# Expert weights loaded as one 16 KB run a partition, token gather and row transposes by strided columns

**Profiler page.** How to read it: one execution, slowest core, us unless ns; L and a number is a source line. 1 busy time by engine, 2 the same in 40 slices (tenths; PEclk the granted TensorE clock), 3 DMA queues, 4 the chain that set the end, 5 groups by cost and what they waited for, 6 DMA issues and landing times.

```text
span 2888.6 us, 31397 instructions
## 1 busy us (share of the span) xinstructions
PE 2523.9 (87%) x11208; PEld 1445.3 (50%) x11208; DVE 961.3 (33%) x2017; ACT 569.6 (20%) x1191; POOL 601.6 (21%) x523
## 2 busy tenths in 40 slices
PE   5989888889989999999578989898999899999994
PEld 3555555554455544445235555555544544444542
DVE  3455555553240010000245454545433310000012
ACT  1423232321000100000323333323210100000003
POOL 1535353530000000000125353535200000000001
PEclk9999998989989999999789999999999899999997
DMA  6011110124247999999531101000153389999993
GB/s 192 30 55 33 54 41 29 43 80 175 105 157 279 378 378 381 388 388 388 188 121 55 55 33 55 33 33 33 69 196 123 118 324 377 369 385 388 389 388 141
DMA packets 315230, 537.55 MB, mean 186 GB/s; under 512 B 42144, under 2 KB 85920, under 8 KB 314144
## 3 DMA queue, kind: packets, MB, share of 16 engines
q1 hardware_dynamic: 309984, 528.39, 51.2%
q0 software_dynamic: 5184, 8.40, 0.8%
HBM read 509.49 MB, written 37.75 MB: 189 GB/s over the span
## 4 chain that ended last, share of the span: by engine, by line
PE 78%; DVE 13%; issue 3%; ACT 3%; SPq 1%; DMA 0%; DVEq 0%; POOL 0%; ACTq 0%; another core or an unknown queue 0%; POOLq 0%
PE psum L914 24%; PE psum L905 9%; PE psum L676 6%; PE psum L825 6%; PE psum L705 5%; PE psum L712 4%; PE psum L840 4%; PE psum L729 4%; DVE sb L1350 3%; PE psum L775 2%; PE psum L630 2%; PE psum L821 2%; PE psum L741 2%; PE psum L624 2%; PE psum L722 2%
## 5 line engine op out<-in xcount | busy, mean ns | idle before, releaser
L914 PE MATMUL psum<-sb 128*64 128x512 f32 x3072 | 702.2, 614 | 56.7 <-ACT sb L958 27.9
L958 ACT COPY sb<-psum 128x512 f32<-128x512 f32 (+7 forms) x478 | 218.3, 491 | 1388.5 <-PE psum L905 283.6
L914 PEld LDWEIGHTS psum<-sb 128*64 128x64 f32 x3072 | 254.4, 141 | 461.7 <-issue 461.7
L705 PE MATMUL psum<-sb 128*128 128x512 f32 x768 | 349.4, 601 | 0.0
L905 PE MATMUL psum<-sb 128*128 128x128 f32 x2176 | 255.6, 279 | 0.0
L905 PEld LDWEIGHTS psum<-sb 128*128 128x128 f32 x2176 | 250.1, 195 | 0.0
L1694 POOL DMA_INDIRECT y_moe<-sb,row_y x32 | 30.9, 966 | 1046.4 <-DVE sb L1533 1046.4
L705 PEld LDWEIGHTS psum<-sb 128*128 128x128 f32 x768 | 141.2, 190 | 191.9 <-issue 191.9
L676 PE MATMUL psum<-sb 128*128 x1024 | 174.4, 326 | 0.0
L825 PE MATMUL psum<-sb 128*128 128x512 f32 x384 | 167.9, 593 | 1.3 <-DVE sb L1384 1.3
L1526 DVE TENSOR_TENSOR sb<-sb,psum 128x512 f32<-128x512 f32 x32 | 22.0, 687 | 436.5 <-PE psum L914 436.5
(11 more groups left out here) (278 smaller groups left out, 2848.4 us busy)
## 6 DMA issues: line engine op xcount, KB each, us to landing
sb<-in_moe_w_gate SPq DMA_DIRECT2D x64, 2048.0 KB, 13.7
sb<-in_moe_w_up SPq DMA_DIRECT2D x64, 2048.0 KB, 18.8
sb<-in_moe_w_down SPq DMA_DIRECT2D x128, 1024.0 KB, 14.5
sb<-in_w_in SPq DMA_DIRECT2D x16, 1536.0 KB, 6.5
sb<-in_w_in SPq DMA_DIRECT2D x24, 512.0 KB, 6.6
gates_d<-sb SPq DMA_DIRECT2D x48, 256.0 KB, 2.0
sb<-gates_d SPq DMA_DIRECT2D x6, 2048.0 KB, 14.4
sb<-in_ssm_w_glu SPq DMA_DIRECT2D x8, 1024.0 KB, 8.3
```

The lines of the kernel that those rows point to most:

```text
L705: mm = pe.matmul(psum[:, b, :], w_gate[:, k, j * P:(j + 1) * P], xT[:, k, :], start=(k == 0), stop=(k == KD - 1))
L914: mm = pe.matmul(psum[half, ebank[stage], :], lhs[:, k, half], w[i][:, k, cols], start=(k == 0), stop=(k == chunks - 1))
L958: copy = lambda o, i: act.copy(o, i)
```

**Old kernel.**

| | us |
|---|---|
| median of 3 runs | 2891.69 (2890.26 to 2892.98) |
| span of the profiled execution | 2888.6 |
| TensorE matmul busy | 2523.9 (87%) |
| TensorE weight load busy | 1445.3 (50%) |
| VectorE / ScalarE / GpSimd busy | 961.3 / 569.6 / 601.6 |
| largest line on the chain that ended last | L914, expert products, 24% |
| second line on it | L905, token gather, 9% |
| mean granted TensorE clock | 0.926 |

**Reference program.**

```
xb = x_pad[row_tok].reshape(n_blocks, MOE_BLOCK, D)
def expert_block(args):
    xi, e = args
    hdn = jax.nn.silu(xi @ w_gate[e]) * (xi @ w_up[e])   # w_gate, w_up: 1024 x 512
    return hdn @ w_down[e]                               # w_down: 512 x 1024
yb = lax.map(expert_block, (xb, block_e)).reshape(R, D)
y = jnp.zeros((T + 1, D), jnp.float32).at[row_tok].add(yb * row_w[:, None])[:T]
```

**Modification.** The partition p of an expert's gate and up matrices now holds rows 8p to 8p+7, and of the down matrix rows 4p to 4p+3, in each case 16 KB of consecutive memory in one run. Before, partition p held rows p, p+128, p+256 and so on, each in a run of 2 KB (the down matrix in halves of 2 KB). To match, the k-th piece of the gather takes every eighth column of x_tok beginning with k (a step of 32 bytes), and the j-th transpose every fourth column of hidden beginning with j (16 bytes). The down matrices of a pair are loaded in two transfers of 2 MB after y1, where there were four of 1 MB after y0 and y1, and y0 waits for both.

```diff
     b_gate_flat = t_in["b_gate"].rearrange("l a b -> l (a b)")
     tok3 = lambda d: d.rearrange("(t p) d -> p t d", p=P)
     rows = lambda d: d.rearrange("(k p) n -> p k n", p=P)
+    runs = lambda d: d.rearrange("(p k) n -> p k n", p=P)
     bcast = lambda d: d.partition_broadcast(P)
     S3 = lambda v, *shape: v.to_broadcast(list(shape))
 
...
             def expert_loads(w, names, q):
 
                 for i in range(2):
-                    sp.dma_start(w[i], rows(t_in[names[0]][l][2 * q + i])).then_inc(names[1][i], 16)
-
-            def down_loads(n, q):
-
-                half = slice(n * BANK, (n + 1) * BANK)
-                for i in range(2):
-                    sp.dma_start(e_down[i][:, :, half], rows(t_in["moe_w_down"][l][2 * q + i])[:, :, half]).then_inc(ed_in[n], 16)
-
-            w_gates, w_ups = ("moe_w_gate", eg_in), ("moe_w_up", eu_in)
+                    sp.dma_start(w[i], runs(t_in[names[0]][l][2 * q + i])).then_inc(names[1][i], 16)
+
+            w_gates, w_ups, w_downs = ("moe_w_gate", eg_in), ("moe_w_up", eu_in), ("moe_w_down", ed_in)
 
             expert_loads(e_gate, w_gates, 0)
             expert_loads(e_up, w_ups, 0)
             filled(sp, 3, "tail", 1)
-            for n in range(2):
-                down_loads(n, 0)
+            expert_loads(e_down, w_downs, 0)
             host(sp, "moe", [go["layer"], go["passed"], go["pass"], range(front_first, front_last + 1)])
             most_chosen = sp.value_load(most[0:1, 0:1], min_val=0, max_val=SEQ)
 
...
                     expert_loads(e_gate, w_gates, q)
                     sp.wait_ge(efull["up"], q)
                     expert_loads(e_up, w_ups, q)
-                    for n in range(2):
-                        sp.wait_ge(efull[f"y{n}"], q)
-                        down_loads(n, q)
+                    sp.wait_ge(efull["y1"], q)
+                    expert_loads(e_down, w_downs, q)
                 host(sp, "passed", [range(pass_first, pass_last + 1), go["pass"]], start=False)
                 for b in STAGES:
                     sp.sem_inc(efree[b], 1)
...
                     with sp.If(most_chosen > ps * SLOTS):
                         expert_loads(e_gate, w_gates, 0)
                         expert_loads(e_up, w_ups, 0)
-                        for n in range(2):
-                            down_loads(n, 0)
+                        expert_loads(e_down, w_downs, 0)
                         host(sp, "pass", [go["passed"]])
                         experts_pass()
                     sp.sem_inc(tick, 1)
...
                         for j in range(4):
                             k = 4 * i + j
                             for t in range(TT):
-                                mm = pe.matmul(bank(stage)[:, j * P:(j + 1) * P], x_tok[:, t, k * P:(k + 1) * P],
+                                mm = pe.matmul(bank(stage)[:, j * P:(j + 1) * P], x_tok[:, t, k::KD],
                                                sel[par][:, t].rearrange("p a b -> p (a b)"), start=(t == 0), stop=(t == TT - 1))
                         mm.then_inc(efull[stage], 1)
 
...
                         pe.wait_ge(he_ready, q + 1)
                         pe.wait_ge(efree["h"], q + 1)
                         for j in range(KF):
-                            mm = pe.transpose(bank("h")[:, j * P:(j + 1) * P], hidden[:, j * P:(j + 1) * P], ident)
+                            mm = pe.transpose(bank("h")[:, j * P:(j + 1) * P], hidden[:, j::KF], ident)
                         mm.then_inc(efull["h"], 1)
                         pe.wait_ge(efree["h"], q + 2)
+                        for i in range(2):
+                            pe.wait_ge(ed_in[i], q * 16 + 16)
                         for n in range(2):
-                            pe.wait_ge(ed_in[n], q * 32 + 32)
                             pe.wait_ge(efree[f"y{n}"], q + 1)
                             product(f"y{n}", hiddenT, KF, e_down, slice(n * BANK, (n + 1) * BANK))
                         dispatch(q + 1, 1 - par)
```

**Forecast.** TensorE was taken to set the pace in the expert stage. With 0 us for DMA, 88 us for the strided gather and some 5 us for transposes, the sum was +93 us, about 2985 us, range 2886 to 3035 us.

**After the run.** Run time went up by 8.7%.

The changed kernel takes 3143.95 us (3143.0 to 3146.1, 4 runs) against 2892.03 us before (2890.26 to 2892.98, 4 runs): 1.0869 times as long, 95% interval 1.0856 to 1.0882, thus 252 us more. The forecast was 2985 us.

A forecast was written before the change was run, and what follows sets the result against it.

The forecast's parts named there:

- Nothing from the transfers: Expert stage: the whole DMA side was put at 0 us, since no piece of the chain waits for a matrix.
- longer runs: Expert-stage matrix loads: reading longer consecutive pieces of memory can save TensorE nothing, 0 us.
- the single down load: Down matrices: one load in place of two saves nothing; issuing it behind y1 (4.4 us) still leaves over 5 us.
- The distance: Expert-stage loads land 13.6 to 18.6 us after issue; their buffers are read again only some 20 us or more after it.
- the length of a down product: Down products: 8.78 us, half of which (4.4 us) was the delay of issuing the down load behind y1.
- The mechanism of the loss: Token gather: strided reading takes twice as long, 58 ns more per load, 126 us over 2176 loads, 70% showing: 88 us.
- the wholly doubled slot: Gather: each load's slot of 113 ns doubles entirely, +246 us; held unlikely, no separate chance given.
- Transposes: Transposes of hidden in the expert stage: 128 of them add up to 58 ns each, some 5 us.

**Why the prediction was wrong.**

**Main cause.** The loss of 252 us comes from the step of 32 bytes by which the token gather reads its weights. The gather of a pair, 64 weight loads, went from 7.25 to 15.32 us, and it stands on the chain that ended last. With only this stride put into the kernel before, the time was 3146.6 us, 254 us more; with only this stride taken out of the changed kernel, 2859.8 us, 284 us less. The two differ because the rest of the change brings 33 us beside a contiguous gather and only 3 us beside the strided one (3146.6 us, one run, against 3143.95 us), where the lower clock falls on other products. In an account by the trace, 32 gathers times 8.08 us make 259 us, and the first gather of each layer adds 12 us more (10.2 to 15.3 and 8.7 to 15.4 us).

**Nothing from the transfers: right for this change about longer runs, wrong about the single down load.** The prediction gave the whole DMA side 0 us, since each load lands well before its buffer is read. The gate loads landed after 9.6 instead of 13.6 us, in the expert stage, and it was worth nothing, since no matmul waited for one. In the old row order, with short runs, the kernel with the down matrices in one load took 2858.9 us, as fast as with the long runs and a contiguous gather, 2859.8 us (there with 3 us for strided transposes). The distance was smaller than the landing times suggest, though. In the kernel before the 16 DMA engines were busy throughout the expert stage (share 1.04, 380 GB/s between 900 and 1038 us); at the 391 GB/s of a gather the 12.6 MB of a pair take 32.2 us by my estimate, and a pair took TensorE 32.5 to 34.3 us. With the pairs at 32.4 us and still short runs, TensorE did wait for a down load in 4 of 32 pairs, for 0.2 to 0.7 us beyond the usual 0.67 us of idle time, and with 16 KB runs in none.

The single load brought 34 us against the 2893.5 us of before, by another road than transfers: the idle time ahead of the first down product fell from 0.24 to 0.04 us (32 times, 6 us), and the lower clock no longer fell on the down products. In the kernel before TensorE is idle but for the transposes for 2.4 us after the up product, and 17 of the 32 down products took 8.78 instead of 7.09 us, 1.69 us more each, 29 us in all. In the one shown here the granted clock averaged 0.56 over the first 3.79 us, thus mostly the lower of its two levels, 1.2 instead of 2.4 GHz:

```profile
core 0: us, PE busy (x) PEld busy (x) DVE busy (x) ACT busy (x) POOL busy (x), PEclk, DMA share, GB/s
...
960.51:964.30 3.79, 3.79 (x10) 1.39 (x12) 0.00 (x0) 0.00 (x0) 0.00 (x0) 0.56 1.02 375
964.30:969.28 4.98, 4.98 (x25) 1.78 (x21) 0.00 (x0) 0.58 (x1) 0.00 (x0) 1.00 1.05 395
```

The counts show it too: 10 matmul instructions in 3.79 us at 0.56, 25 in 4.98 us at full clock. The prediction read 8.78 us as the length of a down product, though 16 matmuls at the pace of the gate and up products (13.97 us for 32) make 6.99 us. That is the sign that was missed.

**The mechanism of the loss: right, its size three times too small.** The prediction took the time to read 128 columns as 58 ns, from the difference of two isolated loads, doubled it, and let 70% of that show: 88 us for the gather. In the stream each load took 113 ns before and 239 ns after, so 126 ns more instead of 58, and all of it shows. The failed step is the sizing of this term: the difference of isolated loads (140 ns for 128 columns, 111 ns for 64) is not the cost of reading in the stream, and there was no slack in which to hide. The gather had no idle time between its loads, and its slot of 113 ns was close to the 122 ns that loads with matmuls of only 2 columns took. The prediction had these numbers, and it named the wholly doubled slot (+246 us) only to call it unlikely. A slot 2.1 times as long is what happened, and the gathers took 271 us more.

**It is the reading that sets the pace, not the clock.** The strided gather takes 15.33 us beside 0 GB/s with a mean granted clock of 0.81, and 15.32 us beside 409 GB/s at full clock, where the contiguous one lengthens from 7.25 to 10.16 us at 0.71. The lower clock that fell into these strided gathers therefore cost nothing.

**Transposes: right.** Their step is 16 bytes, and four of them went from 0.67 to 0.76 us, 3 us in all; 5 us were forecast.

**The account.** Gathers +259 and +12 us, transposes +3 us, idle time -6 us. The lower clock left the down products (17 times 1.69 us, -29 us) and fell on 9 of the 32 gate and up stretches, which now take about 15.6 instead of 13.97 us (+15 us; in the one that begins at 1047.95 us the granted clock was 0.51 over the first 3.45 us). That makes +254 us, and 252 were measured.

**How the cost goes with the step.** With columns 8 bytes apart the gather took 7.65 us and the kernel 2873.9 us, with 16 bytes 15.04 us and 3137.8 us. The Trainium skill says in "SBUF — State Buffer", under Specifications (TRN2), that SBUF has lines of 16 bytes and needs at least two hits in a line for full bandwidth. The runs agree with this: at 8 bytes two float32 values fall into one line and the gather costs 0.4 us more, at 16 bytes one value does and it costs 7.8 us more. The same page, in the note under "Door 1: The DMA port swizzle", allows a free stride of 4 float32; the measurement decides against it, as 4 float32 are the 16 bytes that cost nearly everything.

**What stays open.** Why the lower clock falls on one down product and not on the next isn't shown. The idle time ahead of it doesn't decide it alone: with 0.24 us each time, 17 of 32 were slow in the kernel before, and only 6 of 32 when nothing but the gather was strided; in the kernel with short runs and a single down load the product after 1.34 us without a matmul was slow and those after 0.90, 0.93 and 1.02 us were not, while the slow one of the kernel before shown above had only 0.87 us ahead of it. The run that was to shorten the idle time by moving the waits left it at 0.24 us, so the shorter idle time wasn't tried by itself either.

**What to carry to other kernels.**

A layout that makes transfers longer-run pays nothing where no product waits for a transfer (but look at the busy share of the DMA engines too: where it is full, as here before the change, little is missing for a product to wait), and the step that it forces on TensorE's weights can double a stretch of short matmuls; two neighbouring float32 values for each 16 bytes (a step of 8 bytes) cost little here, a step of 16 bytes nearly as much as 32. Before giving a stretch of weight loads some slack, look whether the load stream has idle time at all: 64 loads without any, at 113 ns each, had nothing to hide behind. And compare the pace of equal products with each other in the chain: 8.78 against 7.09 us for the same work was a lower clock, and a change of one wait and its load brought 34 us beside a contiguous gather, but only 3 us beside the strided one. So what removes such a stretch in one kernel is measured again in the next.

**What the runs showed of the hardware that was not expected.**

- The price of a strided weight read is a jump: 7.25, 7.65, 15.04 and 15.32 us for 64 loads of 128 float32 columns at steps of 4, 8, 16 and 32 bytes.
- The gather at a step of 32 bytes took 15.33 us at a mean granted clock of 0.81 and 15.32 us at 1.00; the contiguous one took 10.16 us at 0.71 and 7.25 us at 1.00.
- The lower clock fell again and again on products of the same kind, and which ones changed with the rest of the loop. In the kernel before it was the down product, 17 of 32 times; with only the gather strided it was 6 down products and 2 gate and up stretches; in the changed kernel 9 gate and up stretches and no down product. In the kernels with a contiguous or 8-byte gather and the single down load, with pairs of some 32.4 to 32.9 us, no product of the stage was slow but for a single one in one trace.
- Runs of 16 KB moved data faster: 436 GB/s in a gather of the changed kernel, against 391 GB/s in the same stretch of the kernel in which only the gather was strided and the runs were of 2 KB. The first row is the changed kernel's:

```profile
1155.00:1168.50 13.50, 13.50 (x58) 13.50 (x58) 0.00 (x0) 0.59 (x1) 0.97 (x1) 0.87 1.02 436
1155.00:1168.50 13.50, 13.50 (x59) 13.50 (x59) 0.02 (x1) 0.58 (x1) 0.97 (x1) 1.00 1.05 391
```
